# Attention score products on half arrays, reordered chain additions, and staging stores issued from ScalarE's queue

### What does this kernel compute?

```python
h = rmsnorm(x, norm_g)
ua, va, ga, q, k, v, gb, xc, gc = split(h @ w_in)          # 2048 x 5632 weights
ya = gelu(ua) * (w_s * mask @ layernorm(gelu(va)) + b_s)   # spatial gating, blocks of 128
yb = attention(q, k, v, sinks, rel_bias)                   # 16 heads of 64, 4 kv heads, chunks of 64, window 128
yc = (trailing_means(xc, 2, 4, 8, 16) - xc) @ w_pool * c_scale
mix = concat(ya * silu(ga), yb * silu(gb), yc * silu(gc))
out = rmsnorm(x + mix @ w_out, final_g)                    # 2048 x 2048 weights
```

### What does the change do?

The scores: q and k are no longer kept twice, at both halves of the partitions. Each score tile of a head was two products over 128 rows (hi and lo of q stacked); it is now three products over 64 rows, and the two heads of a pair use the two halves of the array in turn and write to a bank each. The copies that make k and q ready become one operation over 128 partitions instead of two or four over 64; the masked addition on VectorE becomes four operations instead of two. The reorderings: VectorE adds a product's banks before the jobs and residual additions of the same period, one job starts a period earlier, the split of period 3's weights comes earlier on ScalarE, two residual additions wait for a later count, and the scaling of the first half of the output is one period later. The stores: all of them move from SyncE's queue to ScalarE's, into the period after their job, behind the next weight split.

```diff
-S_AT = (36, 40, 44, 48, step(PAIR_A, 6), step(PAIR_A, 8), step(PAIR_O, 1), step(PAIR_O, 2))
+S_AT = (36, 40, 44, 48, step(PAIR_A, 5), step(PAIR_A, 8), step(PAIR_O, 1), step(PAIR_O, 2))
...
# SyncE: save_split and save_job leave it
             def stage_traffic(J):
-                for t, kind, i in JOBS:
-                    if t + 1 == J:
-                        save_job(kind, i)
                 for t, kind, i in JOBS:
                     if t - 1 == J:
                         load_job(kind, i)
...
# ScalarE
+            def save_split(part, slot, lo, done):
+                sc.dma_start(part[:, 0, :], slot.bitcast(F32)).then_inc(done, 16)
+                sc.dma_start(part[:, 1, :], lo).then_inc(done, 16)
...
-                for a in range(2):
-                    for to in (a, 1 - a):
-                        sc.activation(k_hi[64 * to:64 * to + 64, 2 * pair + a, CHUNK:CHUNK + HS],
-                                      k_stage[pair][64 * a:64 * a + 64, 0:HS], ACT.Copy).then_inc(k_hi_done, 1)
+                sc.activation(k_hi[:, pair, CHUNK:CHUNK + HS], k_stage[pair][:, 0:HS], ACT.Copy).then_inc(k_hi_done, 1)
...
-                if 3 <= J + 1 < TOTAL:
+                if 4 <= J + 1 < TOTAL:
                     split_hi(J + 1)
+                for t, kind, i in JOBS:
+                    if t + 1 == J:
+                        save_job(kind, i)
...
                 if J == 1:
                     for kt in range(KT - SQUARES_LAG, KT):
                         x_square(0, kt)
+                        if kt == KT - 4:
+                            split_hi(3)
...
# ScalarE and VectorE
-                if J == step(PAIR_O + 1, 11):
+                if J == step(PAIR_O + 1, 12):
                     finish_first()
...
# VectorE, add_residual
                 elif k == 1:
-                    ve.wait_ge(y22_added, 8 * p + ST)
+                    ve.wait_ge(y22_added, 8 * p + 2 * ST - 1)
+                elif p < PAIRS - 1:
+                    ve.wait_ge(y_added, added(p, Q_A22, ST - 2))
...
# VectorE, softmax_scores
-                    last = ve.scalar_tensor_tensor(
-                        out=logits[rows, :, 0:P],
...
+                    for a in range(2):
+                        last = ve.scalar_tensor_tensor(
+                            out=logits[rows, 2 * a:2 * a + 2, 0:P],
+                            in0=S_bank[a][rows, :].rearrange("p (t s) -> p t s", t=2)[:, :, 64 * c:64 * c + P],
...
# VectorE, a period
+                if p >= 0 and j % 2 == 1 and J < TOTAL - 1:
+                    add_chain(*divmod((J - IN_GROUPS) // 2, PRODUCTS), range(ST - 1))
                 for t, kind, i in JOBS:
                     if t == J:
                         job(kind, i)
                 for k, t in enumerate((8, 11, 13)):
                     if p >= PAIR_O and j == t:
                         add_residual(p, k)
-                if p >= 0 and j % 2 == 1 and J < TOTAL - 1:
-                    add_chain(*divmod((J - IN_GROUPS) // 2, PRODUCTS), range(ST - 1))
...
# TensorE, scores
-                for a in range(2):
-                    for tl in range(2):
-                        q0 = P * (2 * tp + tl)
-                        for part in (k_hi, k_lo):
-                            mm = pe.matmul(S_bank[tl][:, 256 * a:256 * a + WINDOW], q_stack[:, a, q0:q0 + P],
-                                           part[:, 2 * (i // 4) + a, q0:q0 + WINDOW], start=part is k_hi,
-                                           stop=part is k_lo)
+                for tl in range(2):
+                    q0 = P * (2 * tp + tl)
+                    for k, (q_part, k_part) in enumerate(((0, k_hi), (0, k_lo), (1, k_hi))):
+                        for a in range(2):
+                            rows = slice(64 * a, 64 * a + 64)
+                            mm = pe.matmul(S_bank[a][:, 256 * tl:256 * tl + WINDOW], q_stack[rows, q_part, q0:q0 + P],
+                                           k_part[rows, i // 4, q0:q0 + WINDOW], start=k == 0, stop=k == 2)
```

More of the change, by code:

```diff
@@ L235, in build @@
         at_attn = at[0]
-        k_hi = place("k_hi", [P, KV_HEADS, CHUNK + HS], F32R)
-        k_lo = place("k_lo", [P, KV_HEADS, CHUNK + HS], F32R)
+        k_hi = place("k_hi", [P, 2, CHUNK + HS], F32R)
+        k_lo = place("k_lo", [P, 2, CHUNK + HS], F32R)
+        at[0] = at_attn + 2 * 4 * KV_HEADS * (CHUNK + HS)
         v = place("v", [P, ST, KV_HEADS * DH])
@@ L486, in load_job @@
                     sp.dma_start(a12, mix_first[K_2[i]]).then_inc(a_loaded, 16)
[L488 to L524, removed]
@@ L749, in _ @@
                         pool.wait_ge(exp_done, 4 * m)
-                    pool.tensor_copy(logits[:, :, P:P + 1].rearrange("p (t h) s -> p t (h s)", t=2),
-                                     sink_sb[:, 2 * (n // 2):2 * (n // 2) + 2].unsqueeze(1).broadcast_to([P, 2, 2])
+                    pool.tensor_copy(logits[:, :, P:P + 1].rearrange("p (h t) s -> p h (t s)", t=2),
+                                     sink_sb[:, 2 * (n // 2):2 * (n // 2) + 2].unsqueeze(2).broadcast_to([P, 2, 2])
                                      ).then_inc(sink_set, 1)
@@ L869, in q_tile_hi @@
                     sc.wait_ge(s_ready, 2 * n)
-                for a in range(2):
-                    rows = slice(64 * a, 64 * a + 64)
-                    sc.activation(q_stack[rows, a, :], q_t[rows, 0:HS], ACT.Copy).then_inc(q_hi_done, 1)
+                sc.activation(q_stack[:, 0, :], q_t[:, 0:HS], ACT.Copy).then_inc(q_hi_done, 1)
             def va_out(half):
@@ L882, in va_out, with save_job @@
                                   scale=rstd_col[:, half, st:st + 1]).then_inc(va_evac, 1)
+            def save_split(part, slot, lo, done):
+                sc.dma_start(part[:, 0, :], slot.bitcast(F32)).then_inc(done, 16)
+                sc.dma_start(part[:, 1, :], lo).then_inc(done, 16)
+            def save_job(kind, i):
+                n = STORED[kind, i][2]
+                if kind == "x":
+                    for slot, q, lo in ((0, Q_S1, 15), (1, Q_S3, 14), (2, Q_S2, 12), (3, Q_S4, 13)):
+                        sc.wait_ge(s_lo_done, n + slot + 1)
+                        save_split(x_parts[q, i], stage[:, slot, :], mix[:, lo, :], stored[slot // 2])
+                elif kind == "m":
+                    kt, slot = M_ORDER[i], i % 2
+                    sc.wait_ge(s_lo_done, n + 1)
+                    q, of = (Q_A11, K_1) if kt in K_1 else (Q_A12, K_2)
+                    sc.dma_start(m_parts[q, of.index(kt)].rearrange("p h s -> p (h s)"),
+                                 stage[:, 2 * slot:2 * slot + 2, :].bitcast(F32).rearrange("p h s -> p (h s)")
+                                 ).then_inc(stored[slot], 16)
+                    if i < 8:
+                        sc.dma_start(mix_first[kt], mix[:, kt, :]).then_inc(stored[slot], 16)
+                elif kind == "s":
+                    m1, m2 = sum_tiles(i)[2:4]
+                    sc.wait_ge(s_lo_done, n + 1)
+                    sc.dma_start(m_parts[Q_A22, i].rearrange("p h s -> p (h s)"),
+                                 stage[:, 0:2, :].bitcast(F32).rearrange("p h s -> p (h s)")).then_inc(stored[0], 16)
+                    sc.wait_ge(s_lo_done, n + 2)
+                    save_split(m_parts[Q_S1, i], stage[:, 2, :], m2, stored[1])
+                    sc.wait_ge(s_lo_done, n + 3)
+                    save_split(m_parts[Q_S3, i], stage[:, 3, :], m1, stored[1])
+                else:
+                    a11, a12 = sum_tiles(i)[0:2]
+                    for k, q, lo in ((0, Q_S2, a11), (1, Q_S4, a12)):
+                        sc.wait_ge(s_lo_done, n + k + 1)
+                        if i in AT_ONCE:
+                            save_split(m_parts[q, i], stage_b[:, 2 * (i - 6) + k, :], lo, stored_b)
+                        else:
+                            save_split(m_parts[q, i], stage[:, k, :], lo, stored[0])
             def split_item(slot, src):
@@ L1290, in softmax_scores @@
                     rows = slice(64 * c, 64 * c + 64)
-                    last = ve.scalar_tensor_tensor(
-                        out=logits[rows, :, 0:P],
[L1293 to L1296, removed]
+                    for a in range(2):
+                        last = ve.scalar_tensor_tensor(
+                            out=logits[rows, 2 * a:2 * a + 2, 0:P],
+                            in0=S_bank[a][rows, :].rearrange("p (t s) -> p t s", t=2)[:, :, 64 * c:64 * c + P],
+                            scalar=DH ** -0.5, in1=bias[rows, 2 * i + a, :].unsqueeze(1).broadcast_to([64, 2, P]),
+                            op0=ALU.mult, op1=ALU.add)
                 last.then_inc(scaled, 1)
@@ L1299, in softmax_scores @@
                 if half == 0 and tp == 0:
-                    settle(ve.memset(logits[0:64, 0:2, 0:64], -1e30))
+                    settle(ve.memset(logits[0:64, 0:4:2, 0:64], -1e30))
                 ve.wait_ge(sink_set, m + 1)
@@ L1306, in k_tile_lo @@
             def k_tile_lo(half, pair):
```

(16 more changed lines are left out.)

### Where does the old version spend its time?

One profiled execution on the slowest core, in us unless ns is written; L12 is line 12 of the kernel. 1 busy time (PEld: TensorE's weight loads), 2 busy tenths in 40 slices (PEclk: granted clock), 3 DMA queues, 4 the chain that ended last, 5 costly groups with the idle time before them and its releaser, 6 DMA issues.

```text
span 1269.7 us, 16115 instructions
## 1 busy us (share of the span) xinstructions
PE 1234.1 (97%) x6182; PEld 1022.3 (81%) x6182; DVE 843.7 (66%) x1079; ACT 519.1 (41%) x915; POOL 52.6 (4%) x70
## 2 busy tenths in 40 slices
PE   7999999999999999999999999999889999999996
PEld 6888888888987888888888888788777888788885
DVE  7568676754587677866457677865767665565565
ACT  7455454546454355554343122232332422324135
POOL 3400000003300000000000000000000000000000
PEclk9999999999999999999999999999989999999998
DMA  8489445554563346666886886669997799855769
GB/s 308 125 307 325 161 172 180 171 179 140 200 226 139 131 153 219 218 226 228 349 281 255 310 317 240 199 229 362 376 338 276 273 360 384 313 188 188 289 216 345
DMA packets 98814, 314.15 MB, mean 247 GB/s; under 512 B 10129, under 2 KB 13233, under 8 KB 87345
## 3 DMA queue, kind: packets, MB, share of 16 engines
q1 hardware_dynamic: 98736, 313.12, 68.6%
HBM read 241.77 MB, written 71.30 MB: 247 GB/s over the span
## 4 chain that ended last, share of the span: by engine, by line
PE 80%; DMA 7%; DVE 5%; ACT 3%; issue 2%; POOL 1%; SPq 1%; ACTq 0%; DVEq 0%; POOLq 0%
PE n_bank L1568 14%; PE n_bank L1570 14%; PE n_bank L1569 14%; PE t_bank L1568 9%; PE t_bank L1569 9%; PE t_bank L1570 9%; PE n_bank L1762 2%; DMA raw<-w_dram 2%; PE n_bank L1789 2%; DMA residual<-x_dram 2%; PE n_bank L1773 1%; DMA mix<-x_t_dram 1%; DVE w_lo L1108 1%; PE e_bank L1568 1%; PE e_bank L1569 1%
## 5 line engine op out<-in xcount | busy, mean ns | idle before, releaser
L1108 DVE TENSOR_TENSOR w_lo<-raw,w_hi 128x1024 fp32r<-128x1024 f32 (+1 forms) x116 | 136.9, 1218 | 149.2 <-ACT w_hi L811 148.7
L1568 PE MATMUL t_bank<-op_hi,w_hi 128*128 128x512 f32 x512 | 201.5, 393 | 0.0
L1569 PE MATMUL t_bank<-op_lo,w_hi 128*128 128x512 f32 x512 | 200.6, 392 | 0.0
L1570 PE MATMUL t_bank<-op_hi,w_lo 128*128 128x512 f32 x512 | 200.2, 391 | 0.0
L1568 PE MATMUL n_bank<-w_hi,s_ring 128*128 128x512 f32 x448 | 175.9, 393 | 9.2 <-DVE t L1187 8.0
L1568 PE MATMUL n_bank<-s_ring,w_hi 128*128 128x512 f32 x448 | 178.9, 399 | 4.1 <-DVE t L1187 4.1
L811 ACT ACTIVATE w_hi<-raw 128x1024 fp32r<-128x1024 f32 (+1 forms) x116 | 113.3, 1021 | 157.6 <-PE t_bank L1570 112.7
L1569 PE MATMUL n_bank<-w_lo,s_ring 128*128 128x512 f32 x448 | 175.3, 391 | 0.0
L1570 PE MATMUL n_bank<-w_hi,s_ring 128*128 128x512 f32 x448 | 175.3, 391 | 0.0
L1570 PE MATMUL n_bank<-s_ring,w_lo 128*128 128x512 f32 x448 | 174.9, 390 | 0.0
L1569 PE MATMUL n_bank<-s_ring,w_hi 128*128 128x512 f32 x448 | 174.8, 390 | 0.0
(11 more groups left out here) (225 smaller groups left out, 1885.9 us busy)
## 6 DMA issues: line engine op xcount, KB each, us to landing
s_ring<-x_parts SPq DMA_DIRECT2D x112, 512.0 KB, 5.9
s_ring<-m_parts SPq DMA_DIRECT2D x112, 512.0 KB, 5.7
raw<-w_dram SPq DMA_DIRECT2D x46, 1024.0 KB, 5.1
y_w<-w_b_dram SPq DMA_DIRECT2D x16, 1024.0 KB, 11.2
mix<-x_t_dram SPq DMA_DIRECT2D x56, 256.0 KB, 5.2
m_parts<-stage SPq DMA_DIRECT2D x24, 512.0 KB, 7.4
x_parts<-stage SPq DMA_DIRECT2D x32, 256.0 KB, 2.9
x_parts<-mix SPq DMA_DIRECT2D x32, 256.0 KB, 3.0
```

The costliest lines, as they stand in the source:

```text
L1108: ve.tensor_tensor(w_lo[:, J % 2, part], w_source(J)[:, part], w_hi[:, J % 2, part].bitcast(F32), ALU.subtract).then_inc(lo_done, 1)
L1568: pe.matmul(psum_out, stat[0], mov[0], start=first, stop=False)
L1569: pe.matmul(psum_out, stat[0], mov[1], start=False, stop=False)
L1570: return pe.matmul(psum_out, stat[1], mov[0], start=False, stop=last)
```

### How fast was the old version?

| | before |
|---|---|
| median of 3 runs | 1275.7 us (1270.99 to 1276.23) |
| the profiled execution | 1271.56 us, span 1269.7 us |
| granted TensorE clock, mean | 0.991 |
| PE busy | 1234.1 us (97%) |
| DVE busy | 843.7 us (66%) |
| ACT busy | 519.1 us (41%) |
| DMA queue q1 | 313.12 MB, 68.6% of 16 engines |

### What did the forecast say?

The prediction took TensorE, busy in 97% of the span, to bound the kernel. Its terms, -12 waits, -4 slow products, -2 scores, +2 end, summed to -16 us, about 1259 us; range 1246 to 1274 us.

### What happened to the run time?

The kernel now needs 1.1% less time.

| | before | changed |
|---|---|---|
| median | 1274.67 us (1270.99 to 1276.23, 4 runs) | 1260.55 us (1258.87 to 1261.48, 4 runs) |
| the profiled execution | 1271.56 us, span 1269.7 us | 1260.55 us, span 1258.8 us |
| granted TensorE clock, mean | 0.991 | 0.994 |
| PE busy | 1234.1 us (97%) | 1233.5 us (98%) |
| DVE, ACT busy | 843.7, 519.1 us | 831.9, 499.3 us |

The ratio is 0.9892 with a 95% interval of 0.9867 to 0.9917: 14.1 us faster by the medians, 10.9 us by the two profiled spans, since the profiled run of before was 3.1 us under its median.

A forecast was written before the change was run, and what follows sets the result against it.

The forecast's parts named there:

- The main term: TensorE's waits for VectorE's bank additions and for q and k: of 14.4 us some 12 us go.
- Two smaller ones: Half-array scores, 2 us less in all; stores on ScalarE's queue, charged nothing.
- 4 us of slow products: TensorE's products after the stalls, at 0.43 instead of 0.23 us: some 4 us go with the waits.
- The scores: counted as 2 us saved: 32 score blocks: twelve half-array products, two at a time, take some 0.65 us instead of 0.87; 2 us less with switching.
- The stores: counted as nothing: 160 issues on ScalarE, some 0.74 us each, at most about 120 us, behind the weight split: nothing charged.
- The rival of the forecast: Score blocks: half-array products run one after the other, 1.31 us a block, adding 14 us; no separate chance given.
- The exponentials: On ScalarE: stores might make exponentials or splits late by 1 us in some 15 periods; part of the slower case.
- The forecast's slow case: Halves one after the other (+14 us), stores delaying ScalarE, gains on waiting lost: about 1289 us; chance of slower 0.12.
- The scaling in front of the last residual addition: At the end, scaling of the first half stands before the residual addition at 1247.54 us: 2 us charged.

### Why the prediction came out right, and which of its terms did not

The forecast was 1259 us, 16 us less than before; measured were 1260.55 us, 14.1 us less by the medians and 10.9 by the profiled spans. The main term was right. Two smaller ones were wrong by 14 us together, and gains of 9 us that were not counted hid most of that, so the closeness of the sum is in part luck.

**The main cause is the order of VectorE's work.** TensorE's next product needs the PSUM banks of the last one, and VectorE frees them by its additions. Before, these stood behind the jobs, which wait for stores, and behind residual additions, which wait for loads; a store of 10.84 us held back ScalarE, VectorE and then TensorE in turn. With that one order turned, and nothing else but the counts that go with it, the kernel took 1262.24 us against 1272.48 (ratio 0.9927, 0.9908 to 0.9947). With that order turned back in the full change, it took 1272.56 us (ratio 1.0003, 0.9989 to 1.0016), and TensorE waited for the additions in five places again, 9.5 us. So it is enough for most of the gain, and without it the whole change gains nothing, though parts of it still help: the products were then 4.6 us shorter than before, and the scores cost 4.2 us again.

**The size of that term.** The forecast gave 12 us of waits, out of 14.4 that include 2.3 us for q between the halves, and 4 us of slow products after them. In the traces the products became 17.6 us shorter: idle time of TensorE fell from 13.3 to 1.1 us, and 5.4 us are products that no longer ran slowly. The order alone took 7.5 us from the products: it left a wait of 3.8 us behind one job, and let the wait for the last weight split grow from 1.2 to 3.5 us, in front of which a residual addition now came after the banks. Both are absent in the full change, which also starts one job a period earlier and scales half the output a period later. These two were not tried singly. For the job, the kernel with the additions turned back points to it: its wait at that place was 0.55 us, against 3.9 us before. For the scaling it is argued from the timeline, and it has a price: the stretch after TensorE's last product took 8.2 us with the order alone and 12.2 us in the full change.

**The scores: counted as 2 us saved, measured as 4.2 us lost.** The step was that twelve products on half arrays, two at a time, take 0.65 us instead of 0.87 for a block: 7 us in 32 blocks, of which the forecast left 5 for switching. The overlap is real: a pair advances by 0.11 us, as one full-array product does, so six pairs save 0.22 us against eight products. What failed is the price of switching. The last pair of a block took 0.21 us instead of 0.11, from the first transpose before the block to the first score it took 0.59 instead of 0.41 us, and the first projection product behind the block took 0.34 instead of 0.25 us to its successor (medians of 26 blocks). That is 0.37 us of cost for 0.22 us saved, and a period of attention grew from 13.05 to 13.21 us. With the full-array scores put back into the changed kernel, the two stretches of attention took 207.04 and 210.61 us again instead of 209.18 and 212.71, as before the change. The Trainium skill, in TensorEngine Tiling (Array Packing), section Tiling Modes, says that tiles work in parallel and that a change of tiling mode drains the engine. The trace agrees with the first by 0.11 us a pair; the longer entry and exit fit the second, but no run shows what the engine does in that time. The rival of the forecast, that the halves run one after the other at 0.109 us each, is ruled out by the same pair.

**The stores: counted as nothing, measured as 7.8 us of the span.** The step was that they come behind the weight split on an engine busy in 41%, so their issue is free. An engine's mean load says nothing about one place: eight stores, 0.33 to 0.66 us each to issue, stood in front of the square roots that the second half's statistics need, and ScalarE did nothing for 1.9 us. TensorE waited 3.0 us and ran its products at 0.43 instead of 0.23 us for some five us behind that. With the stores back in SyncE's queue the kernel took 1253.47 us, with a span of 1251.0 against 1258.8 us, and no wait between the halves. With only that one period's order turned, statistics before stores, it took 1255.46 us, with a span of 1253.7 us and 1.3 us of wait left, which the traces lead back to a store on ScalarE behind the weight split: the load that waits for it was issued 3 us later. Some 2.7 us of the price are the slow products, and they are not certain: in the kernel with the additions turned back, the same wait of 3.0 us had none behind it.

The exponentials, which the forecast named as what the stores might make late, were not late: the attention stretches took the same with the stores in either queue. Nor did the second queue make the transfers that TensorE needs faster: the two kinds of operand blocks landed in medians of 5.9 and 5.7 us before, 5.9 and 5.8 after. The Trainium skill says in DMA: Bandwidth & Descriptors, section Issuing engines are not separate DMA queues, that all issuing engines feed the same transfer engines and only issue time is saved. These medians agree. With the additions first and the stores on SyncE, TensorE waited for nothing in the products, so there was no issue time left to save.

**What was not counted, or only in part.** Between the halves the kernel with the stores on SyncE took 92.79 us instead of 97.09: the wait of 2.3 us for q, and 2.0 us of slow products behind it, which the forecast did not have. With q and k kept twice again, the wait came back. The start is 1.3 us shorter: a wait of 1.3 us for a weight split is gone there, and it is gone in every kernel that has the earlier split of period 3's weights, and present in the two that do not. The scaling in front of the last residual addition was charged with 2 us; the stretch after TensorE's last product grew by 2.1 us.

**The sum in the traces:** -17.6 products, +4.2 attention, +1.7 between the halves, -1.3 start, +2.1 end, together -10.9 us, which is the difference of the spans. In the forecast's terms: without the stores on ScalarE the gains would be 25.0 instead of 16 us (19.0 in the products, 4.3 between the halves, 1.7 at the start); against them stand 4.2 us for the scores instead of -2, 7.8 for the stores instead of 0, and 2.1 at the end instead of 2. The forecast's slow case, 1289 us, does not add up as worded: 1259 + 14 + 15 is 1288 us with the gains on waiting kept, and with them lost it would be some 1304 us.

### What carries over to other kernels?

On an engine that works in program order, put what another engine is blocked on (here the additions that free PSUM banks) ahead of work that itself waits for transfers, and then look at what the moved work now delays. Before store issues are moved to a compute engine's queue, find the places where that engine, or a load that waits for the store, is on the chain; its mean load does not tell. A narrower array shape that halves the rows saves only if the product time it saves exceeds the cost of switching into and out of it. Here twelve short products saved 0.22 us and paid 0.37 us; by these numbers a block would have to be some 1.7 times as long to break even, which is an estimate and was not tried.

### What was not expected of the hardware?

A stall of TensorE can cost more than its length, and its length alone does not tell whether it will. The table has the stalls of these traces and how many products behind each took 0.37 to 0.43 us to the next one instead of 0.23, the first product behind the stall left out. "Additions first" is the kernel before with only VectorE's order turned, "additions last" the full change with that order turned back, "full-array scores" the full change with the scores of before, "statistics first" the full change with the statistics ahead of the eight stores.

| stall | kernel, place | slow products behind it |
|---|---|---|
| 3.9 us | before, 893 us | 6 |
| 3.8, 3.5 us | additions first, 892 and 1230 us | 8, 8 |
| 3.4 us | before, 942 us | 12 |
| 3.1 us | additions last, 940 us | 12 |
| 3.0 us | full change, 360 us | 12 |
| 3.0 us | additions last, 361 us | none |
| 2.6 us | full-array scores, 357 us; additions last, 1101 us | none, none |
| 2.3 us | before, 381 us; additions first, 381 us | 10 and 9, scores among them |
| 2.3 us | before, 970 and 1103 us; additions last, 968 us; full-array scores, 382 us | none in any |
| 1.3 us | statistics first, 359 us | none |

The two stalls of 3.0 us are the same wait for the same row statistics in two kernels that differ only in VectorE's order from period 48 on, behind that wait. Over the 8 us around the end of each, the granted clock was 0.57 (full change, 362 to 370 us) and 1.00 (additions last, 360 to 368 us). The row of the 3.4 us stall shows the same 0.57: in part of that stretch the lower of the two levels, 1.2 instead of 2.4 GHz. Its columns are the stretch, its length, then PE, PEld, DVE, ACT and POOL busy with their instructions, PE's granted clock, DMA share and GB/s:

```profile
944.00:952.00 8.00, 6.55 (x17) 5.19 (x18) 7.55 (x8) 3.56 (x5) 0.00 (x0) 0.57 0.96 350
```
